# Normalising a softmax ahead of a group's other work: three attention stages of a two-block transformer, one core

## The chip, the cores and the metric

The kernel runs on one core of one Trainium2 chip. The metric is the device time of one execution, in microseconds (us); the three executions of the kernel before took 3415.13, 3421.34 and 3424.04 us, median 3421.34. The engines are named as in the profile: PE (matmuls), PEld (its weight loads), DVE (the vector engine), ACT (the scalar engine), POOL, and SP, which issues the DMAs.

## The reference

Four layers on 512 tokens ("latent") and, in the first, 256 context tokens, width 1024, all in fp32. Three of them hold the attention that this case is about:

```python
# layer 1, neighbourhood attention: 16 heads, 8x16 window with a bias table, plus all context keys
s = concat([q @ k_window * scale + bias, q @ k_context * scale]); p = softmax(s)
y_lat = (p_loc @ v_window + p_ctx @ v_context) @ na_wo;  y_ctx = context_attention(qc, kc, vc) @ na_wo
# layer 2, sliding window attention: 16 query heads on 4 key heads, rotary, a band of 3 blocks of 128,
# context keys and a sink column in the softmax
p = softmax(concat([s_loc, s_ctx, s_sink])); y_lat = (p_loc @ v + p_ctx @ vc) @ swa_wo
# layer 3, differential attention: 8 heads, two causal softmaxes each
a = p[:, :, 0] - lam * p[:, :, 1];  o = a @ v
o = rmsnorm(o) * silu(z);  y = o @ wo          # and an mLSTM mixer beside it, not touched
h = h + gate * y                               # each layer's MLP or second mixer follows
```

## The kernel before

Every large product is done as three fp32r matmuls (`mm3`, lines 257 to 261, printed below by their callers): an operand is split into a high part and a low rest, `x_hi` and `x_lo`. Weights come in chunks of 1 MB by DMA; ACT copies a chunk to `w_hi` (1.9 us each), POOL subtracts to get `w_lo` (4.6 us each), and PE waits for both. The split of an activation `y` is done the same way: ACT writes `y_hi` from PSUM, DVE writes `y_lo`.

An attention stage is a list of groups `G`. In the first stage (`na_stage`) a group is one pair of heads `i` (0 to 7) with one tile `t`: four tiles of 128 latent queries and a fifth (`t == 4`) for the context queries, 40 groups. In the second (`swa_stage`) a group is a pair of heads and one of four tiles, 32 groups; in the third (`diff_stage`) one of eight heads and one of four tiles, 32 groups. Two sets of PSUM banks take turns, one per group.

Each engine has its own program, written out in order, and the engines meet only at semaphores. For group `G` the steps are

- PE: `turn(G)` transposes the normalised weights `e`; then the group's *filler* (a projection of the next heads, or `output`, the product of an earlier pair's `y` with `wo`); then `weigh(G)`, the product with the values; then perhaps more filler; then `scores(G + 2)`.
- ACT: `copy(G)` moves the transposed weights to SBUF, `exps(G + 1)` takes the exponentials of the next group into `e`, and after `weigh(G)` `high_y(G)` writes `y_hi`.
- DVE: `maximum(G + 1)`; then what belongs to the filler (`gated` or `add` reads a unit of `output` from PSUM and adds it up, `rotate` does rotary, `normalise_qk` the queries and keys); `low_y(G)`, which writes `y_lo` and so frees the group's banks (`set_free`); and `normalise(G + 1)`, which divides `e` by its sums (`combine` in the third stage, which also subtracts the two softmaxes).

`scores(G + 2)` waits for `set_free` of `G` (in the second stage only its last part does, and only for the tiles 1 and 2), and `turn(G + 1)`, which stands behind it on PE, waits for `normalise(G + 1)`.

Filler uses just two PSUM banks in turn (`Linear`, lines 875 to 892): a unit waits until the unit two before it has been read.

```python
    def before(self, n):
        return self.free[n % 2].sem, n // 2
```

In the first stage `output(j, x)` is three such units (two of 6 matmuls of 512 columns, one of 12 of 256), and `gated(j, x)` reads all three. In the third stage `output(j, k)` is one unit of 6 matmuls, four of them in each of the first two tiles of heads 3 and 5, two and then one per tile of head 7. The table `beside` (line 938) says which filler the tiles 2 to 4 of a pair have in the first stage; before, pairs 0 and 6 have none there, and pair 7 has `("wo", 2)`, the output product of pairs 4 and 5. The high and low parts of `y` lie in a ring of four buffers, one for each pair.

Of the kernel before, what the change touches and what calls it, by code (L numbers as in the profile page):

```python
# [8 lines left out]
ACT = mybir.ActivationFunctionType  # L9
# [885 lines left out]
def na_stage(nc, m):  # L895
# [3 lines left out]
    with ExitStack() as ctx:  # L899
        sb = scratch(nc, ctx, m)  # L900
        v = sb("v", [P, 2, 6, 2 * P])
        yh, yl = sb("y_hi", [P, 4, TOK], F32R), sb("y_lo", [P, 4, TOK], F32R)
        qkn = sb("qk_normed", [P, 2, 2, TOK])
        raw, sq = sb("qk_raw", [P, QK, LAT]), sb("qk_sq", [P, QK, LAT])
        bias = sb("bias", [P, 2, 14 * GRID_W])
# [29 lines left out]

        beside = {1: ("vv", 1), 2: ("wo", 0), 3: ("vv", 2), 4: ("wo", 1), 5: ("vv", 3), 7: ("wo", 2)}
        fills = [("qk", 0), ("vv", 0)]
        for i in range(PAIRS):  # L940
            fills += [("qk", i + 1)] if i + 1 < PAIRS else []
# [16 lines left out]
        def banks(G):  # L958
            return m.bank[:, 2 + 3 * (G % 2):5 + 3 * (G % 2), :]
# [8 lines left out]
        with nc.Block() as block:  # L968
# [43 lines left out]
            def _(act):  # L1012
# [59 lines left out]
                def high_y(G):  # L1072
                    i, t = groups[G]
                    act.wait_ge(*weighed.at(G + 1))
                    if t < NEAR:
                        ins = act.activation(yh[:, i % 4, t * P:t * P + P], banks(G)[:, 0, 0:P], ACT.Copy)
                    else:
                        ins = act.activation(yh[:, i % 4, LAT:TOK], banks(G)[:, 2, 0:CTX], ACT.Copy)
                    ins.then_inc(y_high.sem)

                act.preload_act_table_set(EXP_SET)
# [40 lines left out]
            def _(dve):  # L1122
# [14 lines left out]
                def maximum(G):  # L1137
                    i, t = groups[G]
                    s, st = banks(G), stat[:, G % 2, :]
                    dve.wait_ge(*scored.at(G + 1))  # L1140
                    if t == NEAR:
                        dve.tensor_reduce(st[:, 4:8], s[:, 0:2, :].rearrange("p h (c n) -> p h c n", c=2), AX_X,
                                          ALU.max, negate=True).then_inc(maxed.sem)
                        return
                    if t == 0:
                        dve.wait_ge(*bias_in.at(16 * i + 16))
                    if G:
                        dve.wait_ge(*exped.at(G))
                    dve.tensor_reduce(st[:, 2:4], s[:, 2, :].rearrange("p (h n) -> p h n", h=2), AX_X, ALU.max,
                                      negate=True)  # L1150
                    for hd in range(2):
                        ins = dve.tensor_tensor_reduce(s_sb[:, hd, :], s[:, hd, :], bias[:, hd, bias_of(t)], 1.0,
                                                       -3e38, ALU.add, ALU.max, st[:, hd:hd + 1])
                    ins.then_inc(max_parts.sem)
                    dve.wait_ge(*max_parts.at(NEAR * i + t + 1))
                    dve.scalar_tensor_tensor(out=st[:, 4:6], in0=st[:, 0:2], scalar=-1.0, in1=st[:, 2:4],
                                             op0=ALU.mult, op1=ALU.min).then_inc(maxed.sem)
# [20 lines left out]
                def low_y(G):  # L1178
                    i, t = groups[G]
                    dve.wait_ge(*y_high.at(G + 1))  # L1180
                    q, o = (slice(t * P, t * P + P), banks(G)[:, 0, 0:P]) if t < NEAR else (
                        slice(LAT, TOK), banks(G)[:, 2, 0:CTX])
                    dve.tensor_tensor(yl[:, i % 4, q], o, yh[:, i % 4, q].bitcast(F32),
                                      ALU.subtract).then_inc(set_free[G % 2].sem)

                def gated(j, x):
# [22 lines left out]
                for G, (i, t) in enumerate(groups):  # L1209
                    j = i + 1  # L1210
                    if G + 1 < len(groups):
                        maximum(G + 1)
                    kind, x = beside.get(i, ("-", 0))
                    if t >= 2 and kind == "wo":
                        gated(x, (0, 2, 3)[t - 2])
                    if t == 1 and j < PAIRS:
                        normalise_qk(j, 0)
                    low_y(G)
                    if G + 1 < len(groups):
                        normalise(G + 1)  # L1220
                    if t == 1 and j < PAIRS:
                        normalise_qk(j, 1)
                        normalise_qk(j, 2)
                    if t == 2 and kind == "wo":
                        gated(x, 1)
# [4 lines left out]
            def _(pe):  # L1230
# [46 lines left out]
                def output(j, x):  # L1277
                    f = ("wo", j)
                    if x == 0:
                        pe.wait_ge(*chunk_lo.at(fill[f] + 1))  # L1280
                    G = 5 * (2 * j + 1) + NEAR
                    pe.wait_ge(*set_free[G % 2].at(G // 2 + 1))
                    w = [t[:, fill[f] % 2, :].rearrange("p (a n) -> p a n", a=2) for t in (m.wh, m.wl)]
                    for u in range(3):
                        n = use[f] + 3 * x + u
                        pe.wait_ge(*lin.before(n))
                        for k in ((2 * x + u,) if u < 2 else (2 * x, 2 * x + 1)):
                            a, b = (0, LAT) if u < 2 else (LAT, TOK)
                            o = lin.out(n) if u < 2 else lin.out(n)[:, k % 2 * CTX:k % 2 * CTX + CTX]
                            for p in range(2):  # L1290
                                y = (2 * j + p) % 4
                                c = slice(k * P, k * P + P)
                                ins = mm3(pe, o, w[0][:, p, c], w[1][:, p, c], yh[:, y, a:b], yl[:, y, a:b], p == 0,
                                          p == 1)
                        ins.then_inc(lin_done.sem)
# [102 lines left out]
def swa_stage(nc, m):  # L1398
# [3 lines left out]
    with ExitStack() as ctx:  # L1402
# [83 lines left out]
        with nc.Block() as block:  # L1486
# [152 lines left out]
            def _(dve):  # L1639
# [76 lines left out]
                for G, (i, t) in enumerate(units):  # L1716
                    b = beside[i]
                    if G + 1 < len(units):
                        maximum(G + 1)
                    if b[0] == "wo" and i in (3, 5):  # L1720
                        gated(b[1], 2 * t)
                        gated(b[1], 2 * t + 1)
                    if b[0] == "wo" and i in (6, 7):
                        gated(b[1], 4 * (i - 6) + t)
                    if t == 2 and b[0] == "q":
                        rotate(b, 0)
                    if t == 3 and b[0] == "kk":
                        rotate(b, 0)
                    low_y(G)
                    if G + 1 < len(units):  # L1730
                        normalise(G + 1)
                    if t == 3 and b[0] == "q":
                        rotate(b, 1)
                    if t == 3 and b[0] == "kk":
                        rotate(b, 1)
                        context_keys(b[1])
# [206 lines left out]
def diff_stage(nc, m):  # L1943
# [4 lines left out]
    with ExitStack() as ctx:  # L1948
# [77 lines left out]
        with nc.Block() as block:  # L2026
# [167 lines left out]
            def _(dve):  # L2194
# [49 lines left out]
                def add(j, k):  # L2244
                    n = use["wo", j, k]
                    dve.wait_ge(*lin.ready(n))
                    if j:
                        ins = dve.tensor_tensor(m.y[:, k, :], lin.out(n), m.y[:, k, :], ALU.add)
                    else:
                        ins = dve.tensor_copy(m.y[:, k, :], lin.out(n))  # L2250
                    ins.then_inc(lin.free[n % 2].sem)
# [4 lines left out]
                combine(0)  # L2256
                for G, (i, t) in enumerate(units):
                    j = i // 2
                    between = range(0)
                    if i % 2 and j and t < 2:  # L2260
                        between = range(4 * t, 4 * t + 4) if i + 1 < H else range(2 * t, 2 * t + 2)
                    if i + 1 == H and t >= 2:
                        between = range(t + 2, t + 3)
                    if G + 1 < len(units):
                        maximum(G + 1)
                        for k in between[0:2]:
                            add(j - 1, k)
                        combine(G + 1)
                        for k in between[2:4]:
                            add(j - 1, k)  # L2270
                    if t == 1 and i:
                        output_norm(i - 1)
                    if i % 2 == 0:
                        if t == 1 and i:
                            low_y(i - 1)
                        if t == 3:
                            silu(i)
                    else:
                        if t == 0:
                            silu(i)  # L2280
                        if t == 1:
                            low_y(i - 1)
                add(H // 2 - 2, 5)
                add(H // 2 - 2, 6)
                output_norm(H - 1)
                low_y(H - 1)
# [1004 lines left out]
```

## Time and profile before

| | us |
|---|---|
| median of the runs | 3421.34 |
| the profiled execution | 3421.34 |
| its span | 3419.3 |
| PE busy | 2909.7 (85%) |
| DVE busy | 1540.9 (45%) |
| ACT busy | 1069.9 (31%) |
| POOL busy | 754.6 (22%) |
| first stage's groups, first to last transpose | 289.67 to 731.88 |
| second stage's groups | from 1431.37 |
| third stage's groups | from 2183.80 |

The span is the time from the first to the last instruction. A busy share is an average over stages with different limits. A group's length is read as the time from the start of its transposes (`turn`) to the start of the next group's: in the timeline the transposes are the PE rows that read `cst_sb,e`. PEclk is the share of TensorE's full clock that was granted.

### The profile page before, as it was taken

What the parts mean: (1) busy time and instruction counts of PE and PEld (TensorE: products, weight loads), DVE (VectorE), ACT (ScalarE), POOL (GpSimd) and SP (SyncE); (2) the same over time, 40 slices, a digit from 0 to 9 for tenths busy, and PEclk for the clock granted to TensorE, in tenths of its full rate; (3) what the DMA queues carried; (4) which work ended last, traced back from release to release, by engine and by line L of the source; (5) the groups of instructions that cost most, each with busy time, mean ns of one, the idle gap of its engine ahead of it and who ended that gap; (6) DMA issues with size and microseconds to landing.
All of it is one profiled execution on the core that took longest, in us unless ns stands there. A gap on an engine that the chain in (4) does not pass through costs nothing. (4 is left out here: it accounts for less than half of the span.)

```text
span 3419.3 us, 40821 instructions
## 1 busy us (share of the span) xinstructions
PE 2909.7 (85%) x15820; PEld 2293.8 (67%) x15820; DVE 1540.9 (45%) x2517; ACT 1069.9 (31%) x1800; POOL 754.6 (22%) x168
## 2 busy tenths in 40 slices
PE   7967999978999996998788987799878787499886
PEld 2346877756888885766567776577656666487774
DVE  0133344354334344466544434565556566414444
ACT  0034555532222222455432222434322122332221
POOL 0011111101322221211123333222222222133332
PEclk9979999998999998999999999899988888699997
DMA  7821111101212121101012222111111111122221
GB/s 289 305 97 48 36 59 49 47 25 38 71 52 74 49 74 46 50 25 38 25 62 86 86 74 77 62 62 62 62 56 50 49 54 44 37 99 82 77 74 49
DMA packets 54280, 239.51 MB, mean 70 GB/s; under 512 B 4116, under 2 KB 22036, under 8 KB 29848
## 3 DMA queue, kind: packets, MB, share of 16 engines
q1 hardware_dynamic: 54168, 237.99, 19.5%
q8 instruction: 74, 1.21, 0.1%
q14 instruction: 38, 0.31, 0.0%
HBM read 235.87 MB, written 2.10 MB: 70 GB/s over the span
## 5 line engine op out<-in xcount | busy, mean ns | idle before, releaser
L227 POOL TENSOR_TENSOR w_lo<-w_raw,w_hi 128x2048 fp32r<-128x2048 f32 x117 | 539.0, 4607 | 1471.9 <-ACT w_hi L222 1471.9
L259 PE MATMUL bank<-u_hi,w_hi 128*128 128x512 f32 (+1 forms) x1792 | 682.1, 381 | 53.7 <-DVE u_lo L375 36.0
L260 PE MATMUL bank<-u_lo,w_hi 128*128 128x512 f32 (+1 forms) x1792 | 666.8, 372 | 0.0
L261 PE MATMUL bank<-u_hi,w_lo 128*128 128x512 f32 (+1 forms) x1792 | 665.8, 372 | 0.0
L259 PEld LDWEIGHTS bank<-u_hi,w_hi 128*128 128x128 f32 x1792 | 345.9, 193 | 138.0 <-issue 40.0
L261 PEld LDWEIGHTS bank<-u_hi,w_lo 128*128 128x128 f32 x1792 | 345.7, 193 | 58.2
L260 PEld LDWEIGHTS bank<-u_lo,w_hi 128*128 128x128 f32 x1792 | 347.1, 194 | 53.9 <-issue 1.7
L641 DVE SCALAR_TENSOR_TENSOR resid<-bank,mod,resid 128x512 f32<-128x512 f32 (+1 forms) x384 | 242.3, 659 | 189.6 <-PE bank L261 189.0
L259 PE MATMUL bank<-hid_hi,w_hi 128*128 128x512 f32 (+1 forms) x768 | 277.9, 362 | 39.2 <-POOL w_lo L227 37.7
L222 ACT ACTIVATE w_hi<-w_raw 128x2048 fp32r<-128x2048 f32 x117 | 223.2, 1908 | 190.9 <-PE bank L261 189.6
L261 PE MATMUL bank<-hid_hi,w_lo 128*128 128x512 f32 (+1 forms) x768 | 275.7, 359 | 0.0
L260 PE MATMUL bank<-hid_lo,w_hi 128*128 128x512 f32 (+1 forms) x768 | 275.6, 359 | 0.0
L628 DVE TENSOR_TENSOR square<-relu 128x768 f32<-128x768 f32 (+1 forms) x64 | 75.3, 1177 | 377.5 <-ACT relu L552 377.5
L552 ACT ACTIVATE relu<-bank 128x768 f32<-128x768 f32 (+1 forms) x64 | 45.1, 705 | 626.1 <-PE bank L261 626.1
L259 PE MATMUL bank<-y_hi,w_hi 128*128 128x512 f32 x448 | 189.1, 422 | 59.1 <-DVE y_lo L3066 30.9
L259 PE MATMUL bank<-w_hi,u_hi 128*128 128x256 f32 x752 | 215.5, 287 | 15.7 <-DVE u_lo L372 14.4
L260 PE MATMUL bank<-w_lo,u_hi 128*128 128x256 f32 x752 | 213.7, 284 | 0.0
L261 PE MATMUL bank<-w_hi,u_lo 128*128 128x256 f32 x752 | 213.6, 284 | 0.0
L1007 POOL TENSOR_TENSOR w_lo<-w_raw,w_hi 128x2048 fp32r<-128x2048 f32 x16 | 73.2, 4574 | 611.0 <-ACT w_hi L1018 611.0
L259 PEld LDWEIGHTS bank<-hid_hi,w_hi 128*128 128x128 f32 x768 | 146.4, 191 | 70.2 <-issue 45.4
L260 PE MATMUL bank<-y_lo,w_hi 128*128 128x512 f32 x448 | 181.8, 406 | 0.0
L261 PE MATMUL bank<-y_hi,w_lo 128*128 128x512 f32 x448 | 181.1, 404 | 0.0
(358 smaller groups left out, 4665.4 us busy)
## 6 DMA issues: line engine op xcount, KB each, us to landing
w_raw<-stream SPq DMA_DIRECT2D x165, 1024.0 KB, 4.8
ada_more<-stream SPq DMA_DIRECT2D x24, 1024.0 KB, 4.7
w_raw<-stream SPq DMA_DIRECT2D x44, 512.0 KB, 4.5
bias<-bias SPq DMA_DIRECT2D x8, 896.0 KB, 4.6
resid<-h SPq DMA_DIRECT2D x1, 3072.0 KB, 17.7
out<-resid SPq DMA_DIRECT2D x1, 2048.0 KB, 7.3
w_raw<-stream SPq DMA_DIRECT2D x4, 256.0 KB, 3.4
cos_sin<-cst SPq DMA_DIRECT2D x1, 512.0 KB, 7.6
```

The lines of the kernel that those rows point to most:

```text
L222: act.activation(m.wh[:, s, 0:width], m.raw[:, s, 0:width], ACT.Copy).then_inc(m.hi_split, 1)
L227: pool.tensor_tensor(m.wl[:, s, 0:width], m.raw[:, s, 0:width], m.wh[:, s, 0:width].bitcast(F32), ALU.subtract).then_inc(m.lo_split, 1)
L259: pe.matmul(out, lh, rh, start=start, stop=False)
L260: pe.matmul(out, lh, rl, start=False, stop=False)
L261: return pe.matmul(out, ll, rh, start=False, stop=stop)
L552: act.activation(relu[:, par, t, :], m.lin[t][:, 0:tok], ACT.Relu).then_inc(*A.mark(f"e_{g}{t}"))
L628: dve.tensor_tensor(square[:, t, :], relu[:, par, t, :], relu[:, par, t, :], ALU.mult).then_inc(*D.mark(f"s_{g}{t}"))
L641: ins = dve.scalar_tensor_tensor(out=m.h[:, n, a:b], in0=m.lin[n % 2][:, a:b], scalar=m.mod[:, layer, 5, n, w:w + 1], in1=m.h[:, n, a:b], ...
L1007: pool.tensor_tensor(m.wl[:, s, :], m.raw[:, s, :], m.wh[:, s, :].bitcast(F32), ALU.subtract).then_inc(chunk_lo.sem)
```

## The change

In all three stages `normalise(G + 1)` (or `combine(G + 1)`) now stands right behind `maximum(G + 1)` on DVE, ahead of the filler's reads and of `low_y(G)`. In the third stage the reads `add` that stood between and just behind them go to the end of the group's list, behind `silu`, `output_norm` and `low_y`. In the first stage the filler `("wo", 2)` goes from pair 7 to pair 6, and the ring of `y` has three buffers in place of four (`y_hi` and `y_lo` each lose 3 KB per partition).

```diff
# na_stage
-        yh, yl = sb("y_hi", [P, 4, TOK], F32R), sb("y_lo", [P, 4, TOK], F32R)
+        yh, yl = sb("y_hi", [P, 3, TOK], F32R), sb("y_lo", [P, 3, TOK], F32R)
-        beside = {1: ("vv", 1), 2: ("wo", 0), 3: ("vv", 2), 4: ("wo", 1), 5: ("vv", 3), 7: ("wo", 2)}
+        beside = {1: ("vv", 1), 2: ("wo", 0), 3: ("vv", 2), 4: ("wo", 1), 5: ("vv", 3), 6: ("wo", 2)}
...
                     if G + 1 < len(groups):
                         maximum(G + 1)
+                        normalise(G + 1)
                     kind, x = beside.get(i, ("-", 0))
                     if t >= 2 and kind == "wo":
                         gated(x, (0, 2, 3)[t - 2])
                     if t == 1 and j < PAIRS:
                         normalise_qk(j, 0)
                     low_y(G)
-                    if G + 1 < len(groups):
-                        normalise(G + 1)
# swa_stage: the same, maximum and normalise ahead of gated, rotate and low_y
# diff_stage
                     if G + 1 < len(units):
                         maximum(G + 1)
-                        for k in between[0:2]:
-                            add(j - 1, k)
                         combine(G + 1)
-                        for k in between[2:4]:
-                            add(j - 1, k)
                     if t == 1 and i:
                         output_norm(i - 1)
...
+                        if j and i + 1 < H and t < 2:
+                            for k in range(4 * t, 4 * t + 4):
+                                add(j - 1, k)
+                        if i + 1 == H:
+                            for k in ((0, 1), (2, 3), (4,), (5,))[t]:
+                                add(j - 1, k)
```

DVE, first stage, pair 2, tile 3, before. `L1142` is `maximum`, `L1193` and `L1198` are `gated`, `L1183` is `low_y`, `L1171` and `L1175` are `normalise`:

```order
L1142 TENSOR_REDUCE stat<-bank 128x4
L1193 SCALAR_TENSOR_TENSOR resid<-bank,mod,resid 128x512 x2
L1198 SCALAR_TENSOR_TENSOR resid<-bank,mod,resid 128x256 x2
L1183 TENSOR_TENSOR y_lo<-bank,y_hi 128x128
L1171 RECIPROCAL stat<-stat 128x4
L1175 TENSOR_SCALAR e<-e,stat 128x256 x4
```

and in the changed program at the same place:

```order
L1142 TENSOR_REDUCE stat<-bank 128x4
L1171 RECIPROCAL stat<-stat 128x4
L1175 TENSOR_SCALAR e<-e,stat 128x256 x4
L1193 SCALAR_TENSOR_TENSOR resid<-bank,mod,resid 128x512 x2
L1198 SCALAR_TENSOR_TENSOR resid<-bank,mod,resid 128x256 x2
L1183 TENSOR_TENSOR y_lo<-bank,y_hi 128x128
```

The two rows of `normalise` moved past all reads of the group's filler and past `low_y`.

DVE, third stage, head 3, tile 0, before. `L2206` ends `maximum`, `L2212` to `L2217` are `combine`, `L2250` is `add`, `L2223` to `L2228` are `silu`:

```order
L2206 TENSOR_SCALAR stat<-stat 128x2
L2250 COPY y_sum<-bank 128x512 x2
L2212 RECIPROCAL stat<-stat 128x2
L2214 TENSOR_SCALAR stat<-stat,misc 128x1
L2215 TENSOR_SCALAR e<-e,stat 128x256
L2217 SCALAR_TENSOR_TENSOR e<-e,stat 128x256
L2250 COPY y_sum<-bank 128x512 x2
L2223 TENSOR_SCALAR gate<-gate 128x512
L2225 RECIPROCAL gate<-gate 128x512
L2228 TENSOR_TENSOR z<-z,gate 128x512
```

and in the changed program, where the lines have smaller numbers (`L2204`, `L2210` to `L2215`, `L2248`, `L2221` to `L2226`):

```order
L2204 TENSOR_SCALAR stat<-stat 128x2
L2210 RECIPROCAL stat<-stat 128x2
L2212 TENSOR_SCALAR stat<-stat,misc 128x1
L2213 TENSOR_SCALAR e<-e,stat 128x256
L2215 SCALAR_TENSOR_TENSOR e<-e,stat 128x256
L2221 TENSOR_SCALAR gate<-gate 128x512
L2223 RECIPROCAL gate<-gate 128x512
L2226 TENSOR_TENSOR z<-z,gate 128x512
L2248 COPY y_sum<-bank 128x512 x4
```

All four reads moved behind the whole of `combine` and `silu`.

## Rows read from the trace of the kernel before

**Rows 1.** The page: busy time and share of the span of each engine.

```profile
PE 2909.7 (85%) x15820; PEld 2293.8 (67%) x15820; DVE 1540.9 (45%) x2517; ACT 1069.9 (31%) x1800; POOL 754.6 (22%) x168
```

**Rows 2.** Waits of PE: what waited, for what, us in total, times, longest.

```profile
PE bank L1308 <- DVE y_lo L1183: 17.3, 16, 2.2
PE bank L1331 <- DVE e L1169: 9.9, 6, 8.3
...
PE bank L1853 <- DVE e L1690: 17.1, 12, 3.7
...
PE bank L2372 <- DVE e L2217: 22.2, 8, 3.8
```

**Rows 3.** Timeline, first stage, pair 2 tile 3: start, us, engine, instruction.

```profile
447.82 0.75 DVE L1193 SCALAR_TENSOR_TENSOR resid<-bank,mod,resid 128x512 f32<-128x512 f32 x1 [1.61 <-PE bank L261]
448.99 0.28 PE L259 MATMUL bank<-y_hi,w_hi 128*128 128x256 f32 x1
449.48 0.23 ACT L1059 ACTIVATION_READ_ACCUMULATOR e<-bank,stat 128x1 f32 x1
452.38 0.29 DVE L1183 TENSOR_TENSOR y_lo<-bank,y_hi 128x128 fp32r<-128x128 f32 x1 [0.90 <-ACT y_hi L1076]
452.79 1.14 DVE L1175 TENSOR_SCALAR e<-e,stat 128x256 f32<-128x256 f32 x4
452.82 0.45 PE L1308 MATMUL bank<-qk_normed 64*128 64x256 f32 x1 [0.79 <-DVE y_lo L1183]
454.31 1.09 PE L1336 MATMUL bank<-cst_sb,e 128*128 128x128 f32 x8
```

**Rows 4.** Timeline, first stage, pair 6 tile 3, which has no filler.

```profile
684.66 0.22 ACT L1059 ACTIVATION_READ_ACCUMULATOR e<-bank,stat 128x1 f32 x1
...
685.08 0.29 DVE L1183 TENSOR_TENSOR y_lo<-bank,y_hi 128x128 fp32r<-128x128 f32 x1 [3.96 <-ACT y_hi L1076]
...
685.49 1.14 DVE L1175 TENSOR_SCALAR e<-e,stat 128x256 f32<-128x256 f32 x4
```

**Rows 5.** Timeline of DVE, second stage, pair 2, tiles 2 and 3.

```profile
1524.02 0.69 DVE L1644 TENSOR_TENSOR q_rotated<-bank,cos_sin 128x512 f32<-128x512 f32 x1 [0.33 <-PE bank L1792]
...
1526.82 0.28 DVE L1697 TENSOR_TENSOR y_lo<-bank,y_hi 128x128 fp32r<-128x128 f32 x1
...
1532.58 0.29 DVE L1697 TENSOR_TENSOR y_lo<-bank,y_hi 128x128 fp32r<-128x128 f32 x1 [2.62 <-ACT y_hi L1590]
```

**Rows 6.** Timeline of DVE and POOL, third stage, head 3 tile 0.

```profile
2290.47 4.61 POOL L2062 TENSOR_TENSOR w_lo<-w_raw,w_hi 128x2048 fp32r<-128x2048 f32 x1 [15.70 <-ACT w_hi L2074]
2290.64 0.69 DVE L2250 COPY y_sum<-bank 128x512 f32<-128x512 f32 x1 [0.68 <-PE bank L261]
2292.97 2.27 DVE L2215 TENSOR_SCALAR e<-e,stat 128x256 f32<-128x256 f32 x1
2297.32 3.35 DVE L2225 RECIPROCAL gate<-gate 128x512 f32<-128x512 f32 x1
```

**Rows 7.** Stretches: bounds, length, busy time of engines, PEclk, DMA.

```profile
319.64:341.89 22.25, 13.04 (x114) 9.54 (x113) 11.05 (x31) 13.34 (x32) 4.51 (x1) 0.97 0.37 136
432.20:463.01 30.81, 29.08 (x210) 24.02 (x208) 20.48 (x47) 15.50 (x33) 4.70 (x2) 1.00 0.19 64
672.32:740.73 68.41, 50.63 (x394) 40.41 (x393) 34.85 (x88) 30.74 (x75) 4.52 (x1) 0.95 0.12 45
1521.81:1534.66 12.85, 10.75 (x79) 6.38 (x77) 9.29 (x29) 8.14 (x24) 0.00 (x0) 1.00 0.01 2
2288.87:2313.16 24.29, 21.22 (x93) 15.27 (x91) 17.83 (x32) 9.69 (x18) 6.79 (x2) 1.00 0.13 44
2450.96:2473.67 22.71, 14.16 (x60) 9.58 (x59) 18.81 (x38) 9.18 (x21) 4.56 (x1) 0.92 0.13 47
```

**Rows 8.** Stretches, third stage: the same kind of group (even head, tile 3) three times.

```profile
2208.06:2215.66 7.60, 7.60 (x40) 6.16 (x41) 5.84 (x12) 2.78 (x8) 0.00 (x0) 1.00 0.11 45
2279.99:2288.87 8.88, 8.88 (x41) 7.23 (x42) 5.84 (x12) 2.72 (x8) 0.00 (x0) 0.84 0.01 3
2440.51:2450.96 10.45, 10.45 (x40) 8.34 (x41) 5.84 (x12) 2.71 (x8) 0.00 (x0) 0.71 0.00 0
```

More of the change, by code:

```diff
@@ L1075, in high_y @@
                     if t < NEAR:
-                        ins = act.activation(yh[:, i % 4, t * P:t * P + P], banks(G)[:, 0, 0:P], ACT.Copy)
+                        ins = act.activation(yh[:, i % 3, t * P:t * P + P], banks(G)[:, 0, 0:P], ACT.Copy)
                     else:
-                        ins = act.activation(yh[:, i % 4, LAT:TOK], banks(G)[:, 2, 0:CTX], ACT.Copy)
+                        ins = act.activation(yh[:, i % 3, LAT:TOK], banks(G)[:, 2, 0:CTX], ACT.Copy)
                     ins.then_inc(y_high.sem)
@@ L1182, in low_y @@
                         slice(LAT, TOK), banks(G)[:, 2, 0:CTX])
-                    dve.tensor_tensor(yl[:, i % 4, q], o, yh[:, i % 4, q].bitcast(F32),
+                    dve.tensor_tensor(yl[:, i % 3, q], o, yh[:, i % 3, q].bitcast(F32),
                                       ALU.subtract).then_inc(set_free[G % 2].sem)
@@ L1290, in output @@
                             for p in range(2):
-                                y = (2 * j + p) % 4
+                                y = (2 * j + p) % 3
                                 c = slice(k * P, k * P + P)
@@ L1719, in _ @@
                         maximum(G + 1)
+                        normalise(G + 1)
                     if b[0] == "wo" and i in (3, 5):
@@ L1729, in _ @@
                     low_y(G)
-                    if G + 1 < len(units):
-                        normalise(G + 1)
                     if t == 3 and b[0] == "q":
@@ L2258, in _ @@
                     j = i // 2
[L2259 to L2263, printed above, removed]
                     if G + 1 < len(units):
                         maximum(G + 1)
-                        for k in between[0:2]:
-                            add(j - 1, k)
                         combine(G + 1)
-                        for k in between[2:4]:
-                            add(j - 1, k)
                     if t == 1 and i:
@@ L2282, in _ @@
                             low_y(i - 1)
-                add(H // 2 - 2, 5)
+                        if j and i + 1 < H and t < 2:
[4 more added lines that the diff above has]
+                                add(j - 1, k)
                 add(H // 2 - 2, 6)
```

## The prediction, as it was put on record before the run

> **What bounds the kernel now.** I read the page's busy times first, then the waits of PE, then the timeline of one group of each kind, then stretches. The page says that PE is busy 85% of the span and DVE 45% [rows 1], so DVE is not short of time; what can cost is only where it stands in PE's way. The waits of PE show two such places: `scores` of the first stage waits for `low_y` (17.3 us in 16 waits), and the transposes wait for the normalised `e` (9.9 us in the first stage, of which 8.3 is the very first group, 17.1 us in the second, 22.2 us in the third) [rows 2]. The change goes at the latter. But the timeline of one group with filler in the first stage shows what really ends it [rows 3]: `low_y` at 452.38, then `scores` at 452.82 after 0.79 us of idle PE, then the transposes at 454.31. `normalise` follows `low_y` at once and ends at 452.79 + 1.14 = 453.93, beside `scores` and 0.4 us before the transposes could go. There it is hidden already. PE needs `low_y` first and `normalise` second, and the change turns these round.
>
> I work in times from a group's first transpose (T = 0). All durations come from the profiled execution, 3421.34 us with a span of 3419.3; it is the median run too, so the sum is added to 3421.
>
> **First stage, `output` as filler (pairs 2 and 4 before, pairs 2, 4 and 6 after, tiles 2 to 4).** This is the largest single term. The three units of `output` share two banks. In the group of [rows 3] (T = 444.86) the first unit is read by `gated` from 447.82 to 448.57, and the third unit starts at 448.99, with 0.42 us to spare. After the change that `gated` stands behind `normalise`, which waits for the last exponential, 449.48 + 0.23 = 449.71. `normalise` lasts 1.3 (from the end of `low_y`, 452.67, to 453.93) and `gated` 0.75, so the third unit starts at 449.71 + 0.1 + 1.3 + 0.75 + 0.1 = 451.96, not 448.99: 3.0 us later, and with it `weigh`, `y_hi`, `low_y`, `scores` and the next transposes. Worked in the same way tile 2 loses 3.7 (its exponentials end at 5.7 after T, and `gated` of a second `output` comes after `low_y`), tile 4 loses 3.4 (its exponentials end at 4.7, its `normalise` takes 1.55). With 2.8 for tile 3 (0.2 of the lost time is the gap ahead of `scores`) this is 9.9 on the 30.8 us that the three groups take [rows 7]. Two pairs: +19.8.
>
> **First stage, groups with no filler.** The last exponential ends at 684.88, `low_y` starts at 685.08 [rows 4] and `normalise` follows; `scores` starts 0.15 after `low_y`. After the change `normalise` comes between: `low_y` starts at 684.88 + 0.1 + 1.3 = 686.25, 1.1 to 1.2 later, and `scores` with it, which is the last before the transposes. Tiles 2 to 4 of pair 0 (22.25 us [rows 7]) lose 1.0 + 1.1 + 1.3 = +3.4.
>
> **First stage, pairs 6 and 7.** The filler moves from pair 7 to pair 6; the work is the same, and so is the list of weight chunks, its DMAs and its splits, so SP and POOL do nothing in another order. From T of pair 6 tile 2 to the last product of the stage it is 68.4 us now [rows 7]. After: tiles 2 to 4 of pair 6 with filler and blocked as above, 16.3 + 12.2 + 12.1 = 40.6; pair 7 bare, 8.9 + 8.8 + 8.4 + 6.3 (there is no more `scores`) + 4.2 to the last `y_lo` = 36.6. Together 77.2: +8.8. The ring of three buffers costs nothing: the output of pairs 2n and 2n + 1 is done during pair 2n + 2, before pair 2n + 3 writes over the first.
>
> **First stage, the rest.** In tiles 0 and 1, and with values as filler, `scores` stands behind so much PE work that `normalise` is done long before in either order. Only in tile 2 does `normalise` end after `scores` now, by 0.3; three groups: -0.9. First stage: 19.8 + 3.4 + 8.8 - 0.9 = **+31**.
>
> **Second stage.** Here `output` puts at most two units in a group, and both banks are read before the next group: nothing is blocked. But DVE is the loop's bound in the light groups. Take pair 2, tiles 2 and 3, 12.85 us [rows 7]; pairs 0 and 4 are the same. In tile 2 `rotate` runs in the shadow of the exponentials (from 1524.02 on, with `low_y` behind it at 1526.82, so 2.8 to 2.9 us) [rows 5]. After the change it stands behind `normalise` (exponentials end at 4.5, `normalise` at 5.8), so it runs from 5.8 to 8.7 and `low_y` to 9.0. The transposes of tile 3 go early, at 6.1 (gain 0.4), but its `maximum` starts 2.9 late, its exponentials end at 6.7, `normalise` at 8.1, `low_y` at 8.4 (now 4.5, from 1532.58 [rows 5]), and `scores`, whose context part needs it, ends at 10.3, where the group took 6.3. Net +3.5 a pair, three pairs: +10.4. Tile 3 of pair 1 has the same `rotate`: +2.9, and its tile 1 gains 1.0. In pairs 3 and 5 tiles 0 and 3 lose 1.4 and 3.2, tiles 1 and 2 gain 2.5 and 1.9, since `normalise` really was last there: +0.2 each. Pairs 6 and 7 give +3.2 in the same manner. Second stage: **+16**.
>
> **Third stage.** `combine` stood ahead of `low_y` already; what moves are the reads. In tile 0 of heads 3 and 5 PE has four units in two banks, and the third waits for the first `add`, at 2290.64 now [rows 6]. After, that `add` stands behind `combine` and `silu`. `combine` needs the exponentials, which end before the second `add`, and then its `L2215` sits until POOL's split ends: it takes 2.27 us now and ends at 2295.24, POOL at 2295.08 [rows 6]. Started 0.1 later or earlier it ends at the same time, so `combine` ends at 6.9 after T = 2288.87. `silu` is 0.41 + 3.35 + 0.69, mostly the reciprocal [rows 6]: 11.4. `add` to 12.1, third and fourth unit to 15.0, `sums` (it waits for the third `add`), `weigh`, `scores`: 17.2, where the group took 9.7: +7.5. Tile 1: the reads stand behind `combine` (4.2), `output_norm` (5.7) and `low_y` (7.1); the third unit starts at 7.8, not 4.7: +3.1. Together 10.6 on the 24.3 us of the two [rows 7]; two heads: +21.4. Head 7 takes 22.7 us for tiles 0 to 2 [rows 7]: in tile 0 `sums` waits for `add` behind `silu`, +7.6; then tile 1 -3.6, tile 2 +1.3: +5.3. Third stage: **+27**.
>
> **The clock.** PE will now stand idle in places where it was not. What that costs can be seen in three groups with the same work and the same DVE time: they take 7.60 us with the full clock, 8.88 at 0.84 and 10.45 at 0.71 [rows 8], and the latter two come right after a wait of 3.8 us, the longest for `e` in the third stage [rows 2]. So an idle of that size costs 1.3 to 2.9 us afterwards, 2.1 in the middle. By the steps above I count 14 new idles of 3.5 us or more (6 in the first stage, 3 in the second, 5 in the third). 12 of them at 2.1: **+25**. Bounds: 0, if the clock holds, and 26 idles (all from 2.3 us up) at 2.85, +74.
>
> Sum: 31 + 16 + 27 + 25 = 99, so 3421 + 99 = 3520 us.
>
> A rule of the Trainium skill speaks to that last term: its page "TensorE: Matmul & The Clock Gate", section "HAM oscillation — how this bites in real kernels", tells of a kernel whose bursts of matmuls are parted by waits, and says the array falls back to half clock in every one of them, not in some. By it all the new idles would pay, and the upper bound would be the time.
>
> **Rivals.** *A, faster.* The waits for `e` go and nothing takes their place: 17.1 us in the second stage and 9.9 - 8.3 = 1.6 of the first [rows 2], 3421 - 19 = 3402. For it: these waits are real, and `normalise` only moves past reads that DVE has time for. It decides where the reads do not hold PE up, that is if the third unit of `output` found a free bank. Against it: the 0.42 us of room [rows 3], against 3 us that are added. Chance 0.05.
>
> *B, only the bare groups pay.* The blocked banks cost nothing, as PE would fetch other work meanwhile: first stage 3.4 - 0.9 - 1.1 (bare groups of pair 7 against those of pair 6) = +1.4, second +16, third 0, clock 3 idles at 2.1 = 6; 3445. Against it: each engine's program is in order and `weigh` stands behind the unit that waits. Chance 0.12.
>
> *C, the clock pays everywhere.* The lists' loss of 74 and the upper bound of the clock, 74: 3569. For it: the clock did fall after both idles of 3.8 us [rows 8]; and the idles of 9 us in the third stage are longer than any of the waits shown [rows 2]. Against it: part of the half clock falls in time where PE waits anyway. Chance 0.18.
>
> *D, no change.* The group lengths are kept by PE's filler, and later groups give all back. Only pairs 3 and 5 of the second stage look like this. Chance 0.03.
>
> My forecast has the remaining 0.62, with a range of its own of 3495 (no clock loss) to 3550. For 8 in 10 I leave out A, D and most of B, and reach nearly to C: 3478 to 3566. A measurement here can tell about 0.3% (10 us) from no change: faster 0.05, same 0.03, slower 0.92.
>
> **What would show it.** In the first stage a group with `output` should have a PE wait of 3 to 4 us at a matmul of 256 columns for DVE `resid` `L1193`, 9 times, and the three groups of pair 2 should take 40 to 45 us, not 30.8. PE's waits for `e` in the second stage should shrink from 17.1 us to under 8 while those for `y_lo` grow past 20. In the third stage there should be a wait of 9 us for `y_sum` in tile 0 of heads 3 and 5, and DVE should do silu's reciprocal ahead of the four reads. If the third units of `output` start without a wait, the main step is wrong and B or A is right; if the mean clock in the three stages stays as it is, the clock's term is.

## The result, and the profile after

The changed kernel takes 3528.99 us (median of 4 runs, 3521.01 to 3532.18), beside 3421.89 before (median of 4 runs, the three behind the earlier 3421.34 among them): a ratio of 1.0312, with a 95% interval of 1.029 to 1.0336. It is slower by 107 us. The profiled execution took 3519.14 us with a span of 3517.3, 98 us more than the one before. A second measurement of the same kernel gave 3530.03 us, 1.0319 (1.0302 to 1.0336), and a profile with a span of 3525.7. Most groups of the two profiles agree to 0.1 us; where the lower clock fell in another group they differ, by up to 1.9 us. It had been expected that the groups in which PE idles for 2.6 us or more would differ most. They do not: the nine groups with a blocked bank, described below, agree to 0.1 us.

The page's busy times first, as in [rows 1].

```profile
PE 2942.8 (84%) x15820; PEld 2316.3 (66%) x15820; DVE 1540.2 (44%) x2517; ACT 1070.8 (30%) x1800; POOL 754.4 (21%) x168
```

The same 15820 matmuls are busy for 33.1 us more, since some run at the lower clock; DVE, ACT and POOL do what they did, to within 1 us. So two thirds of the 98 us are PE standing idle. The stretches say where: the three stages from their first transposes on, the first to its last `y_lo`, the others to their last transposes, in the kernel before and then in the changed one (bounds, length, busy time of PE, PEld, DVE, ACT and POOL, PEclk, DMA share, GB/s).

```profile
289.67:740.60 450.93, 412.32 (x3018) 340.82 (x3018) 194.11 (x474) 230.45 (x498) 54.99 (x12) 0.99 0.13 45
1431.37:1680.62 249.25, 222.77 (x1494) 158.41 (x1493) 154.55 (x398) 140.89 (x370) 32.16 (x7) 0.98 0.08 30
2183.80:2473.67 289.87, 257.01 (x1306) 202.45 (x1305) 170.23 (x340) 119.39 (x244) 78.12 (x17) 0.95 0.19 62
```

```profile
289.35:794.30 504.95, 435.13 (x3018) 357.30 (x3018) 195.92 (x474) 230.69 (x498) 55.02 (x12) 0.93 0.12 41
1488.27:1754.73 266.46, 232.82 (x1495) 164.96 (x1493) 149.18 (x397) 141.50 (x370) 32.02 (x7) 0.94 0.08 28
2256.54:2576.24 319.70, 261.94 (x1306) 205.42 (x1304) 171.76 (x340) 119.52 (x244) 77.96 (x17) 0.92 0.18 56
```

That is +54.0, +17.2 and +29.8, together 101; the rest of the program, which the change does not touch, came out 3 us shorter. In all three stages the granted clock fell too: 0.99 to 0.93, 0.98 to 0.94, 0.95 to 0.92. The second profile of the changed kernel has 505.7, 270.5 and 321.4 us for the same stages, so a stage's length is known to a few us only.

What PE waited for in the three stages of the changed kernel (what waited, for what, us in total, times, longest) stands against [rows 2].

```profile
PE bank L259 <- DVE resid L1193: 28.5, 9, 3.7
PE bank L1839 <- DVE y_lo L1696: 19.8, 10, 2.8
PE bank L1307 <- DVE y_lo L1183: 19.7, 16, 3.3
PE bank L2366 <- DVE e L2215: 17.2, 6, 3.8
PE bank L259 <- DVE y_sum L2246: 14.7, 3, 8.8
PE bank L259 <- DVE y_sum L2248: 13.2, 2, 8.8
...
PE bank L2335 <- DVE y_sum L2246: 8.8, 1, 8.8
...
PE bank L1851 <- DVE e L1689: 5.8, 5, 1.9
```

The wait at which the change was aimed did shrink: for `e` in the second stage from 17.1 us in 12 waits to 5.8 in 5, in the third from 22.2 in 8 to 17.2 in 6. In its place stand 28.5 us for `resid`, the read of an `output` unit, in exactly nine waits, and 36.7 us for `y_sum`, in six waits of up to 8.8; before, the waits for `y_sum` were four, of 1.4 to 1.6 each.

How one such wait comes about is read in the timeline of the changed kernel in the same group as [rows 3], pair 2 tile 3 (start, us, engine, instruction, idle time before it and what ended it).

```profile
460.36 0.23 ACT L1059 ACTIVATION_READ_ACCUMULATOR e<-bank,stat 128x1 f32 x1
460.62 0.18 DVE L1171 RECIPROCAL stat<-stat 128x4 f32<-128x4 f32 x1 [3.53 <-ACT e L1059]
460.83 1.14 DVE L1175 TENSOR_SCALAR e<-e,stat 128x256 f32<-128x256 f32 x4
461.88 1.40 DVE L1193 SCALAR_TENSOR_TENSOR resid<-bank,mod,resid 128x512 f32<-128x512 f32 x2
462.69 0.49 PE L259 MATMUL bank<-y_hi,w_hi 128*128 128x256 f32 x1 [2.64 <-DVE resid L1193]
467.70 0.29 DVE L1183 TENSOR_TENSOR y_lo<-bank,y_hi 128x128 fp32r<-128x128 f32 x1 [1.26 <-ACT y_hi L1076]
468.14 0.45 PE L1307 MATMUL bank<-qk_normed 64*128 64x256 f32 x1 [0.80 <-DVE y_lo L1183]
```

DVE stands idle for 3.53 us, until ACT's last exponential is done. In the last 2 us of this the product of the first `output` unit already lies finished in its bank, as its last matmul ended at 458.66. Only then come `normalise` and `gated`, and PE's third unit starts at 462.69 after 2.64 us of idle time. At the end of the group `scores` waits for `low_y` exactly as before (0.80 us against 0.79): the old wait is not gone, it comes later.

The third stage has the same picture on a larger scale, in head 3 tile 0, the group of [rows 6].

```profile
2361.26 4.54 POOL L2060 TENSOR_TENSOR w_lo<-w_raw,w_hi 128x2048 fp32r<-128x2048 f32 x1 [15.89 <-ACT w_hi L2072]
2362.69 3.27 DVE L2213 TENSOR_SCALAR e<-e,stat 128x256 f32<-128x256 f32 x1
2366.85 3.35 DVE L2223 RECIPROCAL gate<-gate 128x512 f32<-128x512 f32 x1
2370.84 1.28 DVE L2248 COPY y_sum<-bank 128x512 f32<-128x512 f32 x2
2371.58 0.79 PE L259 MATMUL bank<-y_hi,w_hi 128*128 128x512 f32 x1 [8.80 <-DVE y_sum L2248]
```

`L2213` of `combine` ends at 2365.96, just behind POOL's split (2365.80). `silu` follows, with its reciprocal of 3.35 us, and only then are the two banks read: PE stood still for 8.80 us.

The stretches of the groups on which the prediction's terms rest, in its order: pair 0 tiles 2 to 4, pair 2 tiles 2 to 4, pair 6 tile 2 up to the last group's transposes, second stage pair 2 tiles 2 and 3, head 3 tiles 0 and 1, head 7 tiles 0 to 2. They answer to [rows 7].

```profile
319.19:347.72 28.53, 17.24 (x114) 12.72 (x113) 11.24 (x31) 13.44 (x32) 4.50 (x1) 0.74 0.30 106
437.73:483.16 45.43, 34.19 (x210) 27.99 (x208) 20.39 (x47) 15.49 (x33) 4.71 (x2) 0.89 0.13 44
707.24:789.24 82.00, 55.26 (x378) 43.97 (x377) 34.22 (x87) 28.92 (x72) 4.58 (x1) 0.88 0.10 37
1584.10:1599.66 15.56, 11.02 (x78) 6.29 (x76) 10.10 (x30) 8.25 (x24) 0.00 (x0) 0.99 0.00 2
2359.66:2398.89 39.23, 26.04 (x93) 18.65 (x92) 19.13 (x32) 9.79 (x18) 9.14 (x2) 0.78 0.08 27
2547.47:2576.24 28.77, 15.58 (x60) 10.11 (x58) 19.32 (x38) 9.19 (x21) 4.54 (x1) 0.81 0.11 37
```

The third row ends one group earlier than its partner in [rows 7]. Up to the first product behind the stage, which starts at 794.41 (740.73 before), it is 87.17 us, where it was 68.41.

### The profile page after: what moved, and what is told of

Read it like the earlier page. It is cut to its first block and busy times, and to the rows that moved or that the text cites. A ratio compares the mean times of both kernels' runs of the same rounds, so it can differ in the third digit from the quotient of the medians.

```text
span 3517.3 us, 40821 instructions
## 1 busy us (share of the span) xinstructions
PE 2942.8 (84%) x15820; PEld 2316.3 (66%) x15820; DVE 1540.2 (44%) x2517; ACT 1070.8 (30%) x1800; POOL 754.4 (21%) x168
## 5 line engine op out<-in xcount | busy, mean ns | idle before, releaser
L259 PE MATMUL bank<-u_hi,w_hi 128*128 128x512 f32 (+1 forms) x1792 | 681.1, 380 | 55.2 <-DVE u_lo L375 36.7
L259 PE MATMUL bank<-y_hi,w_hi 128*128 128x512 f32 x448 | 196.5, 439 | 112.6 <-DVE y_lo L3060 30.9
L259 PE MATMUL bank<-w_hi,u_hi 128*128 128x256 f32 x752 | 215.1, 286 | 15.7 <-DVE u_lo L372 14.4
L259 PEld LDWEIGHTS bank<-y_hi,w_hi 128*128 128x128 f32 x448 | 97.9, 219 | 148.4 <-DVE y_lo L3060 34.2
```

Source lines behind the costliest of these rows:

```text
L259: pe.matmul(out, lh, rh, start=start, stop=False)
```

## The experiments

The open points were four: whether the third stage's and the first stage's losses are the reads' new places (and not, say, the ring of three or the moved filler), whether blocked banks or the waits for `low_y` carry the first stage, how much of it is the clock, and whether the change holds a part that is worth having.

**Third stage as before.** The other two stages are the changed kernel's.

```diff
# diff_stage: the reads of `add` and their table `between` as before the change
 maximum(G + 1)
+for k in between[0:2]:
+    add(j - 1, k)
 combine(G + 1)
+for k in between[2:4]:
+    add(j - 1, k)
 ...
-if j and i + 1 < H and t < 2:
-    for k in range(4 * t, 4 * t + 4):
-        add(j - 1, k)
 ...                          # head 7's reads likewise
```

> The changed kernel with the third stage as before. The third stage's groups took 289.9 us before and 319.7 in the changed kernel (first to last transpose, 31 groups). If each stage pays for itself, this run is 29 to 30 us under the changed kernel's 3529: 3499 to 3500. If the stages disturb each other (half clock carried over, chunks arriving late), it is off that by more than 5 us.

It took 3492.1 us, 1.0205 (1.0188 to 1.0222). Its third stage is 290.9 us long, against 319.7 in the changed kernel and 289.9 before, and the waits of 8.8 us for `y_sum` are gone; PE's waits for `e` there are the old 22.2 us in 8. So this stage's 29 us come from the reads' place. The median is 7 to 8 us below the 3499 to 3500 expected, which by the expectation's own sign (more than 5) would mean that the stages disturb each other. The profiles speak against a fixed effect of that kind. This run's profiled execution is 26 us shorter than the changed kernel's first and 34 shorter than its second. Beside the first, the second stage is 2.0 us shorter here and the first stage 4.2 longer; beside the second, they are 6.1 shorter and 3.5 longer. With the third stage this makes up both differences to 1 us. The groups that differ there have the same code and another clock, for instance tile 0 of pair 4 in the second stage: 9.78 us at 1.00 here, 11.36 at 0.85 in the changed kernel. Why the clock fell in one execution and not in the other, the runs do not show.

**First stage's order as before.** The filler in pair 6 and the ring of three are kept.

```diff
# na_stage
 maximum(G + 1)
-normalise(G + 1)
 ...
 low_y(G)
+if G + 1 < len(groups):
+    normalise(G + 1)
```

> The changed kernel with normalise behind low_y again in the first stage alone; the output product stays at pair 6 and the ring at three buffers. It parts the order from the move. The traces have the first stage 52 us longer. My steps say the order is all of it and the move costs nothing by itself: 3529 - 52 = 3477, the groups of pair 6 tiles 2 to 4 at 12.7, 9.5 and 8.7 us and those of pair 7 at 7.5, 7.4, 7.0 to 7.7. Rival: the move has a price (pair 7 is now five bare groups in a row, which may let the clock fall): 3482 or more.

It took 3468.76 us, 1.013 (1.0113 to 1.0146). That is 8 below what was expected, and what the other two stages add to the kernel before: 3421.9 + 17.2 + 29.8 = 3468.9. That this agrees to 0.2 us is luck, since in this run's own profile those two stages are 267.1 and 323.7 us long, nearly 5 more than in the changed kernel's first. From pair 6 tile 2 to the last transposes of the stage, this kernel:

```profile
672.49:731.98 59.49, 45.40 (x378) 37.08 (x377) 34.36 (x87) 28.87 (x72) 4.58 (x1) 1.00 0.14 52
```

and the kernel before, in which the groups with filler come second:

```profile
672.32:731.88 59.56, 42.76 (x354) 34.20 (x352) 32.05 (x83) 28.78 (x72) 4.52 (x1) 0.97 0.14 52
```

It is the same length to 0.1 us. The nine groups with `output` take 12.66, 9.46 and 8.72 us again, the bare ones of pair 7, tiles 0 to 2, 7.33 to 7.37. From first to last transposes the stage takes 442.3 us, before 442.2. Up to its last `y_lo` it is even 3.6 us shorter (447.4 against 450.9), as no filler is left behind the last transposes; but the stretch from there to the second stage is 6.4 us longer (697.2 against 690.8). So the moved filler and the smaller ring show no cost and no gain in the run, and the first stage's 54 us come from the place of `normalise`, ahead of `gated` and `low_y` (58 beside this run's 447.4, in which the filler has the same place).

**Reads first, then `normalise`, then `low_y`.** This parts the two mechanisms of the first stage: the banks of `output` come free as before, `low_y` still stands behind `normalise`.

```diff
# na_stage
 maximum(G + 1)
-normalise(G + 1)
 ...
 if t >= 2 and kind == "wo":
     gated(x, (0, 2, 3)[t - 2])
+if G + 1 < len(groups):
+    normalise(G + 1)
```

> The changed kernel, first stage: gated ahead of normalise, low_y still behind it. It parts the blocked banks from the late low_y. If the third unit of output waiting for its bank is the main cost, the nine groups with output go from 18.0, 13.9, 13.5 us back to about 12.7, 9.9, 9.8, since only low_y is late by 0.4 to 1.0: some 39 us, so 3490. If the loss comes from low_y being late (rival), these groups stay above 12 in tiles 3 and 4 and the run stays above 3510. The bare groups stay at 9.5 to 10.2 either way.

It took 3491.23 us, 1.0197 (1.018 to 1.0214). Pair 2 tiles 2 to 4, and the stage:

```profile
438.54:470.24 31.70, 28.91 (x210) 24.06 (x208) 20.30 (x47) 15.49 (x33) 5.50 (x2) 1.00 0.18 63
289.60:752.80 463.20, 417.74 (x3018) 345.12 (x3018) 192.84 (x474) 230.45 (x498) 54.96 (x12) 0.97 0.13 44
```

No wait for `resid` is left. Of the stage's 54.0 us, 41.7 were the blocked banks with what they bring on; 12.3 remain (15.8 beside the 447.4 of the run before), most of it in the six bare groups (8.65 to 10.2 us each, against 7.0 to 7.7), where PE now waits for `low_y`, 23.8 us in 16 waits. Moving `gated` ahead of `normalise`, one place in DVE's list, gave back three quarters of the stage's loss.

**The wait filled with useless matmuls.** In the changed kernel PE runs ten matmuls into a bank that nobody reads, in the place where it waits for the third unit's bank. The results are untouched; only PE's idle time goes, not the wait.

```diff
# na_stage, PE's output(j, x, warm=G), third unit
+if u == 2 and warm is not None:
+    pe.wait_ge(*copied.at(warm + 1))
+    for _ in range(10):
+        pe.matmul(banks(warm)[:, 1, :], m.wh[:, fill[f] % 2, 0:P], m.uh[:, 0, 0:LAT],
+                  start=True, stop=True)
 pe.wait_ge(*lin.before(n))
```

> The changed kernel, and in the first stage PE does ten useless matmuls of 512 columns into a bank of its own set while the third unit waits in the nine groups (idle 2.6 to 3.7 us there); results are not touched. The dependences stay the same. Worked out at full clock the groups should take 16.3, 12.2, 12.1 us; measured 18.0 to 19.0, 13.9, 13.5. If the half clock after the idle is the difference, each group loses about 1.5 us: 3529 - 14 = 3515 and PEclk in the stage near its old level. If the difference is something else (my sum was wrong), the groups stay and so does the time: 3527 to 3531.

It took 3511.25 us, 1.0266 (1.0239 to 1.0292): doing more work made it faster than the changed kernel. Its pair 2 tiles 2 to 4 and the stage, and then what is left of the idle time at that wait:

```profile
438.29:479.23 40.94, 36.57 (x240) 29.49 (x239) 20.40 (x47) 15.49 (x33) 4.71 (x2) 1.00 0.14 48
289.50:780.70 491.20, 440.94 (x3108) 361.23 (x3108) 195.81 (x474) 230.56 (x498) 55.06 (x12) 0.97 0.12 42
```

```profile
PE bank L259 <- DVE resid L1193: 7.9, 9, 1.4
```

With the clock at 1.00 the three groups take 40.94 us, and one by one 16.48, 12.37 and 12.09, where the prediction worked out 16.3, 12.2 and 12.1 at full clock. In the changed kernel they take 45.43 at 0.89. The read came no earlier: in tile 3 the third unit starts 6.9 us after T in both kernels. The order itself costs 10.1 us in three groups (40.94 against 30.81), the clock that its idle time brings on another 4.5; over the nine groups the latter is 14.4 us.

**A selective form, on the kernel before.** `normalise` goes ahead of `low_y` only where, by the trace, it was last: tile 1, and tile 2 of the pairs with output or values beside it.

```diff
# on the kernel before; na_stage: early = t == 2 and kind == "vv"
# swa_stage: early = t == 1 or (t == 2 and b[0] == "wo")
 maximum(G + 1)
+if early:
+    normalise(G + 1)
 ...
 low_y(G)
-if G + 1 < len(units):
+if G + 1 < len(units) and not early:
     normalise(G + 1)
```

> The kernel before, with normalise ahead only where the traces say that it ended the group and that scores(G + 2) doesn't wait for low_y: second stage, tile 1 always and tile 2 beside an output product; first stage, tile 2 beside values. Everything else as before. By my steps the second stage gains 1.0 in pair 1, 3.5 to 4 each in pairs 3 and 5, 3.5 to 4 in pairs 6 and 7, and the first 0.4 in each of three groups: 12 to 13 us, 3422 - 12.5 = 3409, ratio 0.9963. If the gains of these groups are given back by the next one, whose maximum starts up to 1.6 us late (rival), the second stage stays at 249 us and the run at 3418 to 3422.

It took 3415.51 us (11 runs), 0.998 (0.9971 to 0.9989), against 3422.61 of the kernel before: 7 us faster, about half of what was expected. (The profiled execution is the slowest of the eleven, 3423.57 us, so only its second stage is read here: 5.7 us shorter than before.) The second stage and its wait for `e`:

```profile
1440.00:1683.50 243.50, 223.80 (x1495) 158.77 (x1493) 153.46 (x397) 141.47 (x370) 32.09 (x7) 0.97 0.09 31
```

```profile
PE bank L1859 <- DVE e L1693: 10.2, 8, 3.4
```

The wait fell from 17.1 us to 10.2 only. Of the groups, tile 1 of pair 1 gained 1.05 us and tile 2 of pairs 3 and 5 gained 2.34 and 0.90. Part of the 2.34 is the clock, which was 0.81 in that group before and is 1.00 here; in pair 5 it stayed low (0.81 and 0.78). Tile 1 of pairs 3, 5, 6 and 7 gained only 0.35 to 0.40. There, as read in pair 3, the exponentials themselves end late, at 6.9 to 7.0 us, since `maximum` sits behind POOL's split until 4.7; `normalise` ends at 8.4 instead of 8.8. The early place is worth something, but there it can only give the 0.4 us for which `normalise` waited behind `low_y`.

**Third stage with the reads ahead of `silu`.** On the changed kernel; `combine` stays ahead of the reads.

```diff
# diff_stage
 combine(G + 1)
+if i % 2 and j and i + 1 < H and t < 2:
+    for k in range(4 * t, 4 * t + 4):
+        add(j - 1, k)
+if i + 1 == H:
+    for k in ((0, 1), (2, 3), (4,), (5,))[t]:
+        add(j - 1, k)
 ...                          # output_norm, silu, low_y
-        if j and i + 1 < H and t < 2: ...   (the same reads)
```

> The changed kernel; in the third stage the reads add stand right behind combine, ahead of silu, output_norm and low_y, not at the end of the list. It tells what silu's reciprocal of 3.35 us costs and what combine. Tile 0 of heads 3 and 5 took 9.7 us before and 19.6 and 18.3 changed. With the reads behind combine alone the third unit starts at 7.6 and not at 11.7 to 12.2: 12.8 at full clock, 14 to 15 with the half clock after the shorter idle of 4.7 us. Tile 1 took 14.6 and 19.6 and 18.9; silu now runs into it, so 17.5 and up. The stage 320 to some 306 us. If combine, stalled by POOL to 6.9, is the main cost (rival), tile 0 stays above 17 and the stage above 315.

It took 3514.49 us, 1.0268 (1.0253 to 1.0284), and the stage 308.7. Head 3 tiles 0 and 1 as a stretch, DVE and POOL in tile 0, and the wait of PE:

```profile
2370.56:2403.68 33.12, 24.11 (x93) 17.43 (x91) 19.02 (x32) 9.69 (x18) 6.69 (x2) 0.90 0.09 32
```

```profile
2372.17 4.53 POOL L2060 TENSOR_TENSOR w_lo<-w_raw,w_hi 128x2048 fp32r<-128x2048 f32 x1 [15.80 <-ACT w_hi L2072]
2373.26 0.17 DVE L2210 RECIPROCAL stat<-stat 128x2 f32<-128x2 f32 x1 [1.60 <-ACT e L2106]
2373.59 3.26 DVE L2213 TENSOR_SCALAR e<-e,stat 128x256 f32<-128x256 f32 x1
...
2377.29 1.28 DVE L2248 COPY y_sum<-bank 128x512 f32<-128x512 f32 x2
2383.74 3.35 DVE L2223 RECIPROCAL gate<-gate 128x512 f32<-128x512 f32 x1
```

```profile
PE bank L259 <- DVE y_sum L2248: 9.0, 2, 4.7
```

Tile 0 of head 3 fell from 19.64 us to 13.94 (9.67 before). The reads start 6.7 us after T instead of 11.2: 4.5 of the 5.7 us regained are `silu`, mostly its reciprocal, and the rest came with the clock, 0.88 in this group where it was 0.74. The remaining 4.3 are `combine`, which still ends behind POOL's split, with what the clock of 0.88 costs; no run parts these two. Tile 1 stayed at 19.19 (19.59 in the changed kernel), as `silu` now runs into it and its `maximum` starts 3.2 us after T instead of 0.1. So the stage gained 11.0 us on the changed kernel's first profile (12.7 on its second), not the 13.7 expected.

No run puts the second stage's old order back by itself. Its loss of 17 to 21 us is read from the length of the stage and from its waits.

## Why the prediction was right, and where it was off

The time, 3528.99 us, lies 9 us over the forecast and within its range, and the cause is the one forecast. Of the rivals, A (faster) and D (no change) fell with the sign. B, in which blocked banks cost nothing, fell with the nine waits for `resid` and with the reads-first run: where the banks come free in time, 41.7 of 54.0 us go.

**The blocked banks of the first stage.** Right in mechanism and in size. Nine waits, 28.5 us, and the order's own share 10.1 us for three groups where 9.9 was worked out. The pair's 45.43 us lie 0.4 above the 40 to 45 forecast (pair 4 took 46.27), and that is clock.

**Bare groups.** Too small. 3.4 us was forecast for pair 0, and 6.3 came; for pair 6 tile 2 to the stage's end 8.8 against 18.8 (87.17 - 68.41). In the latter 4.9 us lie in the groups with filler (45.50 against 40.6) and 5.1 in pair 7 (41.67 against 36.6). PEclk is 0.74 in pair 0's groups. The step that failed is the count of idles. It took in those of 3.5 us or more and found 14; of that size only 8 came (3 in the first stage, none in the second, 5 in the third). But the bare groups' waits for `low_y` (2.6 to 3.3 us) and the `resid` waits of 2.6 us brought half clock too.

**Second stage.** Too large. Pair 2's two groups lost 2.7 us, not 3.5 (tile 3 took 9.50, against 10.3 in the sum), and tile 3 of pair 1 took 9.94 where 10.6 was worked out. The term that was mis-sized is the end of tile 3, seen in its timeline in the changed kernel:

```profile
1597.87 0.28 DVE L1696 TENSOR_TENSOR y_lo<-bank,y_hi 128x128 fp32r<-128x128 f32 x1
1598.20 0.70 PE L1839 MATMUL bank<-k_rotated,q_rotated 64*128 64x256 f32 x2 [2.84 <-DVE y_lo L1696]
...
1599.66 0.69 PE L1851 MATMUL bank<-cst_sb,e 128*128 128x128 f32 x2
```

The prediction had `low_y` end at 8.4 after T and the transposes 1.9 us behind it, at 10.3. It ended at 8.0 (1597.87 + 0.28 - 1590.16), and the transposes followed 1.5 us later: only the context part of `scores` was left, as the rest had been done before the wait of 2.84 us. In pairs 3 and 5 the sum of +0.2 each came out (+0.2 and +0.3 measured), but its parts did not: tile 1 gained 0.9 and 1.1 us where 2.5 was worked out, tile 2 gained 2.5 and 2.3 (1.9), tile 3 lost 2.0 and 2.5 (3.2). There the agreement is luck. In all +16 and the clock's share of 6 (3 idles at 2.1) made 22 us, and 17.2 came, in the second profile 21.3.

**Third stage.** Tile 0 of heads 3 and 5 took 19.64 and 18.31 us, where 17.2 was worked out at full clock; tile 1 took 19.59 and 18.92, where 17.7 was; the wait of 9 us for `y_sum` is there (8.8), and the reciprocal stands ahead of the reads. Head 7 lost 6.1 where 5.3 was forecast. The stage as a whole gained back some of it in groups where the clock happened to hold (head 1 tile 1 took 8.10 us, in the second measurement 10.01), so that 29.8 (second profile 31.6) stand against 27 and 10 for the clock, 5 idles at 2.1. The last two stages thus came out under the forecast and the first above it, 54 against 31 and 13 for the clock, 6 idles at 2.1.

**The clock.** Right in kind, too small. The time at the lower of the two levels (1.2 GHz, 2.4 being the full clock) in a stretch is 2 x (1 - PEclk) x its length: for the three stages before 9 + 10 + 29 = 48 us, after 71 + 32 + 51 = 154, so 106 more. The run with useless matmuls took 71 - 29 = 41 of it away in the first stage and was 13.8 us shorter there: 0.34 us for each. By that (an estimate, from one stage and from PEclk in hundredths) the clock costs 36 of the 101 us and the order 65, where 25 and 74 were forecast. The two misses, -9 and +11, nearly cancel, so that the total speaks for neither term. Rival C, by which every new idle pays, is nearly right on how often the clock falls and wrong on what it costs. In the first stage all nine groups with a blocked bank show 0.82 to 0.91. In the second stage the 2.84 us of idle above leave the clock of pair 2's two groups at 0.99, but it falls just behind them, in tile 0 of pair 3; the same wait in tile 3 of pair 0 is followed by a lower clock in tile 0 of pair 1. These two groups before,

```profile
1464.03:1473.79 9.76, 9.70 (x57) 7.00 (x56) 5.36 (x15) 6.34 (x13) 0.00 (x0) 1.00 0.01 2
1534.66:1542.89 8.23, 7.05 (x46) 4.74 (x45) 6.68 (x16) 5.17 (x11) 0.00 (x0) 1.00 0.00 0
```

and in the changed kernel:

```profile
1523.55:1534.91 11.36, 11.30 (x57) 8.19 (x56) 4.72 (x13) 6.34 (x13) 0.00 (x0) 0.85 0.01 1
1599.66:1609.45 9.79, 8.55 (x45) 6.08 (x45) 5.86 (x15) 5.32 (x11) 1.21 (x1) 0.84 0.00 0
```

So an idle can be paid for in the group behind it: tile 0 of pair 1 has the same work and no longer waits than before, and takes 1.6 us more. Of the shorter waits in the second stage not all were: in the second measurement one of 2.32 us (pair 3 tile 3) is followed by a group at 0.82, one of 2.31 us (pair 5 tile 3) by one at 1.00. The price is what C had wrong: it put 2.85 us on each of 26 idles, and the nine blocked groups got back 14.4 us, 1.6 each, when their idle time was filled.

The Trainium skill's page "TensorE: Matmul & The Clock Gate", section "HAM oscillation — how this bites in real kernels", has the array fall back in every gap of a kernel whose bursts are parted by waits. The traces agree for the nine blocked banks and for the waits of 2.84 us; the waits of which the page tells are of 3 to 5 us, and the shorter one of 2.31 us here was not followed by half clock. With rival C's price for each, the rule gives 3569, which is 40 us too long.

Of the forecasts of what would show, two just missed: PE's waits for `y_lo` in the second stage were to grow past 20 us, and came to 19.8; and of the nine waits for `resid`, forecast at 3 to 4 us, the three in tile 3 were 2.6.

## What to carry to other kernels

An engine's list is in order, so an instruction put first "because somebody waits for it" makes everything behind it wait for its own inputs: before moving it up, look at what its input waits for (here 3.5 us for ACT) and at who waits for the instructions behind it. A read that frees one of two banks of a running product comes first, what is short of its input comes next, and a long step that nobody waits for (here a reciprocal of 3.35 us) comes last. Price the idle time that a change creates twice: once as itself and once, by groups of the same work with and without it, as the clock that is lost behind it.

## What the runs showed of the hardware

Ten useless matmuls in a wait made the kernel faster: three groups at 0.89 took 45.43 us, with the wait filled 40.94 at 1.00, though the read that PE waited for came no earlier.

Some DVE operations whose operands are all in SBUF sat until POOL's 4.5 us operation ended, and others did not. In the last experiment's rows `TENSOR_SCALAR` at `L2213` starts at 2373.59 and ends with POOL (2376.85, POOL 2376.70), 3.26 us, where the same operation over twice the columns takes 0.48 in a tile without a split, while the small `RECIPROCAL` of 2373.26 ran in 0.17 beside POOL. Size does not decide: before the change, in the second stage, a `SCALAR_TENSOR_TENSOR` on two columns of `stat` took 2.77 us and ended at 1547.63, POOL's split at 1547.61. Reads of a PSUM bank were not held either: `L2250` in [rows 6] took its 0.69 us right under POOL's split. The Trainium skill's page "SBUF — State Buffer", section "Terms", says that VectorE and GpSimd share one pair of ports, which one of them holds for a whole instruction while the other stands blocked; the trace agrees with this for `L2213`. What it means for an order: a stalled step ahead of a bank's read makes POOL's work a part of PE's wait, at most 4.3 us in the group above, the clock's part included.
